# One subtraction of 2048 words for the low part of a weight unit in place of two of 1024 words

### What is the reference?

```python
def _swiglu(h, w_gate, w_up, w_down):
    return (jax.nn.silu(h @ w_gate) * (h @ w_up)) @ w_down

def _moe(h, router_w, router_b, exp_gate, exp_up, exp_down):
    ...
    for e in range(N_EXPERTS):
        y = y + combine[..., e:e + 1] * _swiglu(h, exp_gate[e], exp_up[e], exp_down[e])
    return y
```

### What does the change do?

VectorE waits until both halves of `w_hi` are there, and then does one subtraction over the whole unit in place of one over each half. The single instruction counts `w_ready` up by two. ScalarE's casts, the loads, their waits and TensorE's are as they were.

```diff
         def dve_split(dve, n, e=None):
-            s = n % SPLIT
-            for part, cols in enumerate(unit_parts(n)):
-                dve.wait_ge(sem("w_hi_ready"), val(2 * n + part + 1, 2 * FFN_UNITS, e))
-                nc.vector.tensor_tensor(w_lo[:, s, cols], raw[:, n % RAW, cols], w_hi[:, s, cols].bitcast(F32),
-                                        ALU.subtract).then_inc(sem("w_ready"), 1)
+            s, cols = n % SPLIT, slice(0, unit_parts(n)[1].stop)
+            dve.wait_ge(sem("w_hi_ready"), val(2 * n + 2, 2 * FFN_UNITS, e))
+            nc.vector.tensor_tensor(w_lo[:, s, cols], raw[:, n % RAW, cols], w_hi[:, s, cols].bitcast(F32),
+                                    ALU.subtract).then_inc(sem("w_ready"), 2)
```

### What did one profiled run look like?

One profiled execution on the slowest core, in us unless ns is written; L12 is line 12 of the kernel. 1 busy time (PEld: TensorE's weight loads), 2 busy tenths in 40 slices (PEclk: granted clock), 3 DMA queues, 4 the chain that ended last, 5 costly groups with the idle time before them and its releaser, 6 DMA issues.

```text
span 2046.1 us, 21552 instructions
## 1 busy us (share of the span) xinstructions
PE 1843.5 (90%) x8100; PEld 1487.6 (73%) x8100; DVE 1310.4 (64%) x1567; ACT 1002.0 (49%) x1336; POOL 137.1 (7%) x101
## 2 busy tenths in 40 slices
PE   6899799988998996899869898899999999999994
PEld 4677655767876876788748687687878787878783
DVE  5466423267335336666735554798989898989897
ACT  6454512124323323344324333476767776768671
POOL 1053000013000003000300000000000000000001
PEclk9899755589999997989779999899999999999997
DMA  9456300033334332456205454698989898989892
GB/s 332 158 185 229 106 0 6 6 114 116 114 125 171 124 113 89 150 192 233 81 22 182 147 164 145 209 373 285 373 306 374 302 381 296 373 303 376 283 377 93
DMA packets 198096, 409.53 MB, mean 200 GB/s; under 512 B 12879, under 2 KB 45242, under 8 KB 197946
## 3 DMA queue, kind: packets, MB, share of 16 engines
q1 hardware_dynamic: 195018, 398.20, 56.4%
q0 software_dynamic: 2928, 9.45, 1.4%
HBM read 405.62 MB, written 1.98 MB: 199 GB/s over the span
## 4 chain that ended last, share of the span: by engine, by line
PE 80%; DVE 10%; ACT 4%; issue 3%; DMA 1%; POOL 1%; SPq 0%; DVEq 0%; ACTq 0%; POOLq 0%
PE ps L443 21%; PE ps L445 21%; PE ps L444 21%; DVE w_lo L404 4%; PE ps L1134 2%; ACT w_hi L398 2%; PE ps L1107 2%; PE ps L802 2%; PE ps L804 2%; PE ps L980 1%; PE ps L822 1%; ACT hf L1245 1%; PE ps L633 1%; PE ps L813 1%; PE ps L617 1%
## 5 line engine op out<-in xcount | busy, mean ns | idle before, releaser
L404 DVE TENSOR_TENSOR w_lo<-raw,w_hi 128x1024 fp32r<-128x1024 f32 x758 | 922.1, 1256 | 330.9 <-ACT w_hi L398 324.3
L398 ACT CAST w_hi<-raw 128x1024 fp32r<-128x1024 f32 x758 | 765.3, 1050 | 449.6 <-PE ps L445 344.8
L443 PE MATMUL ps<-w_hi,gT_hi 128*128 128x512 f32 x792 | 316.9, 400 | 28.4 <-issue 28.4
L445 PE MATMUL ps<-w_hi,gT_lo 128*128 128x512 f32 x792 | 311.4, 393 | 0.0
L444 PE MATMUL ps<-w_lo,gT_hi 128*128 128x512 f32 x792 | 311.1, 393 | 0.0
L443 PE MATMUL ps<-w_hi,prodT_hi 128*128 128x512 f32 x528 | 210.5, 399 | 8.8 <-DVE prod_dense L1856 5.2
L445 PE MATMUL ps<-w_hi,prodT_lo 128*128 128x512 f32 x528 | 207.3, 393 | 0.0
L444 PE MATMUL ps<-w_lo,prodT_hi 128*128 128x512 f32 x528 | 207.1, 392 | 0.0
L443 PEld LDWEIGHTS ps<-w_hi,gT_hi 128*128 128x128 f32 x792 | 150.1, 189 | 60.9 <-issue 31.4
L445 PEld LDWEIGHTS ps<-w_hi,gT_lo 128*128 128x128 f32 x792 | 150.2, 190 | 32.5
L444 PEld LDWEIGHTS ps<-w_lo,gT_hi 128*128 128x128 f32 x792 | 150.3, 190 | 29.8
(11 more groups left out here) (335 smaller groups left out, 2196.6 us busy)
## 6 DMA issues: line engine op xcount, KB each, us to landing
raw<-in_exp_gate SPq DMA_DIRECT2D x176, 512.0 KB, 5.3
raw<-in_exp_up SPq DMA_DIRECT2D x176, 512.0 KB, 5.2
raw<-in_exp_down SPq DMA_DIRECT2D x176, 512.0 KB, 5.4
raw<-in_w_mod SPq DMA_DIRECT2D x96, 512.0 KB, 4.8
raw<-in_w_in_conv SPq DMA_DIRECT2D x24, 512.0 KB, 4.5
raw<-in_ffn_gate SPq DMA_DIRECT2D x22, 512.0 KB, 4.0
raw<-in_ffn_up SPq DMA_DIRECT2D x22, 512.0 KB, 5.0
raw<-in_ffn_down SPq DMA_DIRECT2D x22, 512.0 KB, 3.9
```

What stands on the lines that cost most here:

```text
L398: nc.scalar.copy(w_hi[:, s, cols], raw[:, n % RAW, cols]).then_inc(sem("w_hi_ready"), 1)
L404: nc.vector.tensor_tensor(w_lo[:, s, cols], raw[:, n % RAW, cols], w_hi[:, s, cols].bitcast(F32), ALU.subtract).then_inc(sem("w_ready"), 1)
L443: nc.tensor.matmul(out, a[0], b[0], start=start, stop=False)
L445: return nc.tensor.matmul(out, a[1], b[0], start=False, stop=stop)
```

### What were the times without the change?

| what | value |
|---|---|
| median of 3 runs | 2060.28 us (2056.06 to 2061.7) |
| the profiled execution's own time | 2047.91 us |
| its span in the trace | 2046.1 us |
| TensorE busy | 1843.5 us (90%) |
| VectorE busy | 1310.4 us (64%) |
| ScalarE busy | 1002.0 us (49%) |
| DMA | 409.53 MB, mean 200 GB/s |
| chain that ended last | PE 80%, DVE 10%, ACT 4%, issue 3%, DMA 1%, POOL 1% |

### What was expected?

The prediction took the expert stage as bound by TensorE, busy 294.5 of 300 us, and many earlier restarts by a weight unit's split. It summed 2060 + 18 - 1 + 4 to about 2081 us, 8 in 10 between 2058 and 2110.

### Faster or slower?

Change in run time: +2.4%.

The kernel after the change takes 2108.09 us (median of 4 runs, 2105.07 to 2110.03) against 2058.17 us before (median of 4 runs, 2055.28 to 2061.7): ratio 1.024, 95% interval 1.0218 to 1.0263, so 50 us slower.

What follows compares the result with a forecast made beforehand.

Steps and rivals of the forecast that it cites:

- the expert stage, the term that was mis-sized: Expert stage: first half's raw buffer comes free about 1.1 us later, some reloads start late; 4 us slower.
- a lookahead of two units: Expert stage: expected to hide most of the later w_lo, which is ready 0.9 us later wherever VectorE waits for ScalarE.
- The restarts before the expert stage: Chain before 1230 us: about 20 cast-then-pair pieces, w_lo 0.9 us later at each; 18 us slower.
- The fixed cost: VectorE's subtractions: some 0.1 us fixed, merged one 2.28 us; 0.08 us less per unit, about 30 us of VectorE.
- any gain from it on the path: Where VectorE runs units back to back: the chain gains 0.08 us each, 1 to 2 us in all.
- The strongest way to the other side: Expert stage: VectorE at 0.89 busy holds it, restart latency is hidden; about 2045 us; chance of over 0.3% faster 0.14.

### Why was the prediction right and wrong?

The forecast was slower, 2081 us with a range of 2058 to 2110. The change made the kernel 50 us slower, 2058.17 to 2108.09 us: the direction was right, and the size was less than half of what was measured.

- **Main cause, the expert stage, the term that was mis-sized: forecast 4 us, measured 32.** With the merged subtraction in the expert stage alone the kernel took 2091.56 us against 2059.41 us. The step said that a lookahead of two units would hide most of the later w_lo, and that some reloads would start late because the first half's raw comes free about 1.1 us later; it put 4 us on them, with no sum behind the figure. What it missed is that the three raw buffers go round in a loop that was already close to TensorE's pace: a raw half is loaded again when its subtraction has ended, and its next cast waits for that landing. The first half is in fact held 2.2 us longer and the second 0.9, and the second's load is issued 0.4 us later on top. In the chain after, one round is 8.65 us (subtraction 2.30, issue 0.37, landing 4.75, cast 1.06), all of it between VectorE, DMA and ScalarE. Over most of the stage a round took 10.50 us in place of 9.89 in the mean, although landings got quicker (a median of 4.8 us in place of 5.5 for one kind of load). ScalarE's waits for landings went from 38.4 us to 85.0 us in that stage; in a window of 300 us TensorE went from 294.5 to 279.0 us busy, and DMA from 338 to 307 GB/s.
- **What shows it.** With half the bytes of every expert load the landing took 3.1 us in place of 4.8, and the merged form then lost only 2.4 us of that stage against two subtractions with the same half loads (789.2 and 786.8 us, one execution each, at a mean granted clock of 0.991 and 0.983, which may hide up to 6 us). So the later w_lo by itself is nearly hidden, as forecast; the loads behind it weren't.
- **Which half matters.** The prediction named the first half's raw. With only that released later, by some 1.2 us, the kernel lost 7 us. With two subtractions that both wait for the second cast, which frees the second half 1.0 us later as well, it lost 53 us. Together with the half loads this points to the late start and through it the second half's raw; no run frees the second half late by itself.
- **The restarts before the expert stage: 18 us forecast, right in size and mechanism.** Twenty places in the chain at 0.9 us were counted; the trace of the kernel before has 18. Merging there costs 2108.09 - 2091.56 = 16.5 us by the medians and 17.9 by the traces up to the 4501st matmul, and the chain after shows both casts, 2.0 us, ahead of the subtraction at such places.
- **The fixed cost: near in size, by luck.** The merged instruction takes 2.29 us against 2.36 for the pair, and 2.28 was estimated. But the two durations that the estimate names, 0.68 us for 512 words and 2.36 for twice 1024, give 0.18 us fixed and 2.18 merged when solved, not 0.1 and 2.28. VectorE's busy time fell by 41 us where 30 were forecast; any gain from it on the path, forecast as 1 to 2 us, was outweighed and was not measured by itself.
- **The strongest way to the other side, that VectorE's own share holds the expert stage:** it didn't. Its busy time fell there from 266.6 to 237.6 us of 300 and the stage took longer.

The direction was no luck, since the restarts alone make the kernel slower; the share of the expert stage was missed by a factor of eight. The rows had a sign of it: DMAs at 0.95 of the window, and ScalarE already waiting 0.57 us for a landing. That was read as a small nuisance beside a TensorE at 98%. In the trace before, the second half's cast began a median of 0.3 us after its landing, so half of the rounds had less than that to give to a delay of 1 us; after, the median is 0.02 us.

### What carries over to other kernels?

Where a buffer goes round through load, cast and use, add up one round of it and divide by the number of buffers; if that is close to the pace of the engine that bounds the stage, latency put into the round can no longer be hidden, whatever the engines' shares of busy time say. Here it was 8.65 us over three buffers, 2.9 us per unit, against 3.1 us per unit of the kernel before. Part of it can come back: here the landings got 0.7 us quicker, and the mean round grew by 0.6 us where the subtraction and the issue added 1.5. Merging two instructions saves a fixed cost once, but it starts when the last input is there and frees its inputs when the last word is read. Price both ends, and on the path of the buffer, not only of the result.

### What did the runs show of the hardware?

The merged subtraction of 2048 words took 2.29 us and one of 1024 words 1.22 us, in a back-to-back pair 2.36. The Trainium skill, page "VectorE: DVE Perf Modes", section "The TRN2 errata — SBUF-src ops pay a fixed extra latency per instruction", gives a float32 addition of two tensors of N elements as (N + 151)/0.96 ns. Taken for the subtraction, that is an estimate of 2.29 and 1.22 us; the traces agree. Two single instructions less one merged would be 0.16 us by that estimate, but the pair spans 2.36 us and not twice 1.22, as its two records overlap, so the merge saves only 0.07 us.

Four subtractions of the kernel before took 7.96 us, 1.99 each in place of 1.22, while GpSimd was at work on its rotations (from 150.57 to 173.04 us without a pause of over 0.1 us). From the chain before:

```profile
154.50 7.96 DVE w_lo L404 x4
```

Merged, two took 6.59 us in such a stretch (133.21 to 139.80 us), 3.3 each in place of 2.29. The change neither caused nor healed this. That GpSimd is the cause is suggested by the coincidence alone; no run tests it.
